# Issue order and gating of the opening loads in an eight-core hybrid attention layer

## The diff under test

On GpSimd's queue the small load of the sample tokens (`xsT`) and the two masks go behind x tile 1. Tile 2 waits for the lead unit V of tile 0, tile 3 for the lead unit Q of tile 1, and tile t from 4 on for unit RQ of tile t - 2 (before: t - 3). On SyncE's queue the second table of cosines and sines (`cs[1]`) and the two small sample constants wait until x tile 0 has landed. Nothing is computed differently.

```diff
     def pool_main(e):
-        e.dma_start(out=xsT, in_=d_xsT.rearrange("p (k n) -> p k n", k=8)).then_inc(m_xs.sem, 16)
         e.dma_start(out=wR, in_=d_wR.rearrange("p (k f) -> p k f", k=8)).then_inc(m_wR.sem, 16)
         for t in range(8):
-            if t >= 4:
-                e.wait_ge(m_un.sem, m_un.at[("RQ", 0, t - 3, 0)])
+            if t == 2:
+                e.wait_ge(m_un.sem, m_un.at[("V", 0, 0, 0)])
+            elif t == 3:
+                e.wait_ge(m_un.sem, m_un.at[("Q", 0, 1, 0)])
+            elif t >= 4:
+                e.wait_ge(m_un.sem, m_un.at[("RQ", 0, t - 2, 0)])
             e.dma_start(out=xT[:, t], in_=d_xT[t].rearrange("p (k f) -> p k f", k=8)).then_inc(m_xT[t].sem, 16)
             if t == 0:
                 e.dma_start(out=wA[0], in_=d_wA[0].rearrange("p (k f) -> p k f", k=8)).then_inc(m_wA[0].sem, 16)
                 e.dma_start(out=eye, in_=dc["eye"][:, :]).then_inc(m_eye.sem, 16)
-            if t == 2:
+            if t == 1:
+                e.dma_start(out=xsT, in_=d_xsT.rearrange("p (k n) -> p k n", k=8)).then_inc(m_xs.sem, 16)
                 e.dma_start(out=maskT, in_=dc["maskT"][:, :]).then_inc(m_masks.sem, 16)
                 e.dma_start(out=maskD, in_=dc["maskD"][:, :]).then_inc(m_masks.sem, 16)
...
     def sp_main(e):
         e.dma_start(out=esink[:], in_=d_sinkp[:, :]).then_inc(m_const.sem, 16)
-        for t in range(2):
-            e.dma_start(out=cs[t][:, :], in_=dc["CS"][:, t * 512:(t + 1) * 512]).then_inc(m_cs[t].sem, 16)
+        e.dma_start(out=cs[0][:, :], in_=dc["CS"][:, 0:512]).then_inc(m_cs[0].sem, 16)
         for n in range(2):
             e.dma_start(out=ktab[n].rearrange("p x r f -> p (x r f)"), in_=dc["ktab"][KU[n][2]]).then_inc(m_kt[n].sem, 16)
+        e.wait_ge(m_xT[0].sem, 16)
+        e.dma_start(out=cs[1][:, :], in_=dc["CS"][:, 512:1024]).then_inc(m_cs[1].sem, 16)
```

## The program it belongs to

```python
h = jnp.einsum('bsd,de->bse', x, w_in)
qa, ka, va, ga, qb, kb, vb, gb = jnp.split(h, SPLIT_IDX, axis=-1)
qa = _rope(qa, pos); ka = _rope(ka, pos)          # first 16 of 64 features of each head
...
for _, d in ((128, 1), (512, 4), (2048, 16)):
    m, den, o = _band_partial(_dilate(qa, d), _dilate(ka, d), _dilate(va, d))
    parts.append(...)
oa = _merge(parts)
...
mix = concat([oa * silu(ga), ob * silu(gb)])
y = layer_norm(ALPHA * x + mix @ w_o)
```

## The kernel as it stood

| | before |
|---|---|
| time, median of 3 runs | 1106.76 us (1106.56 to 1108.24) |
| profiled execution, time / span of its slowest core | 1102.24 us / 1100.7 us |
| spans of the 8 cores | 1080.3 to 1100.7 us |
| busy share: PE, DVE, ACT | 77%, 60%, 52% |
| DMA share of core 7 in 17-30, 30-42, 42-54, 54-70, 70-110 us | 1.04, 0.99, 0.84, 0.67, 0.69 |
| PE busy in the 12 us from 42 to 54, over the 8 cores | 0.66 to 4.96 us |
| start of RQ of tiles 5, 6, 7 on PE (core 7) | 100.29, 107.39, 114.35 us |

### Its profile

The page is one execution under the profiler, slowest core; times in us unless marked ns, Lnnn a source line. Parts: engine busy times, 40 slices in busy tenths (PEclk is TensorE's granted clock), DMA queues, the critical chain, the costliest instruction groups (busy, mean ns, idle before and its releaser), DMA issues.

```text
span 1100.7 us, 24781 instructions; the slowest of 8 cores (1080.3 to 1100.7 us)
## 1 busy us (share of the span) xinstructions
PE 850.8 (77%) x8788; PEld 491.3 (45%) x8788; DVE 655.0 (60%) x1314; ACT 571.8 (52%) x902; POOL 50.7 (5%) x78
## 2 busy tenths in 40 slices
PE   3488679769698798787787877888888778678775
PEld 2254436536456456463554543434443434243332
DVE  1145455756766667666464553465756677696686
ACT  0244247536556565575666446465645455455563
POOL 2000000210001010100000000000000000000000
PEclk9799979879989899897796888999999998999898
DMA  9976541677745666553431234124232545332333
GB/s 151 162 137 130 124 92 20 103 129 131 164 88 84 133 131 154 106 98 87 100 110 20 56 66 149 46 67 131 86 103 85 143 128 138 92 129 76 113 119 133
DMA packets 132211, 118.64 MB, mean 108 GB/s; under 512 B 60556, under 2 KB 113564, under 8 KB 130172
## 3 DMA queue, kind: packets, MB, share of 16 engines
q1 hardware_dynamic: 101468, 92.19, 29.7%
q0 software_dynamic: 30624, 24.88, 17.4%
HBM read 107.35 MB, written 33.64 MB: 128 GB/s over the span
## 4 chain that ended last, share of the span: by engine, by line
PE 45%; DVE 16%; ACT 13%; issue 12%; DMA 10%; SPq 3%; DVEq 1%; ACTq 0%; POOL 0%; POOLq 0%
PE ps_u L843 15%; PE ps_u L855 9%; PE ps_u L850 6%; PE ps_o L915 5%; PE scores L879 4%; ACT arena L1043 3%; PE ps_d L931 3%; ACT arena L1085 2%; DVE arena L1398 2%; DMA arena<-arena 2%; DMA t_v<-arena 2%; DMA arena<-wA 2%; DVE arena L1358 2%; DMA pkva<-arena 2%; ACT arena L1122 1%
## 5 line engine op out<-in xcount | busy, mean ns | idle before, releaser
L843 PE MATMUL ps_u<-xT_sb,arena 128*128 128x512 bf16 x1024 | 269.3, 411 | 53.6 <-DMA xT_sb<-xT 17.0
L1043 ACT ACTIVATE arena<-scores 128x1024 bf16<-128x1024 f32 (+1 forms) x236 | 239.9, 1020 | 123.7 <-PE scores L879 122.5
L1358 DVE TENSOR_TENSOR arena<-arena 128x1024 bf16<-128x1024 bf16 (+1 forms) x236 | 161.0, 683 | 147.4 <-ACT arena L1043 145.0
L855 PE MATMUL ps_u<-arena,xT_sb 128*128 128x128 bf16 x2560 | 174.6, 232 | 51.3 <-DVE arena L1184 35.2
L855 PEld LDWEIGHTS ps_u<-arena,xT_sb 128*128 128x128 bf16 x2560 | 162.4, 105 | 64.9 <-issue 61.9
L843 PEld LDWEIGHTS ps_u<-xT_sb,arena 128*128 128x128 bf16 x1024 | 98.3, 104 | 180.9 <-issue 98.9
L850 PE MATMUL ps_u<-arena 128*128 128x512 bf16 x512 | 123.9, 388 | 38.4 <-ACT arena L1017 12.7
L915 PE MATMUL ps_o<-arena 128*64 128x128 bf16 (+1 forms) x1616 | 103.7, 246 | 47.6 <-DVE arena L1358 28.5
L879 PE MATMUL scores<-arena 64*128 64x128 bf16 (+1 forms) x1616 | 112.1, 257 | 18.0 <-DMA arena<-arena 12.1
L915 PEld LDWEIGHTS ps_o<-arena 128*64 128x64 bf16 x1616 | 57.4, 115 | 116.5 <-issue 111.2
L931 PE MATMUL ps_d<-arena 128*64 128x256 bf16 (+2 forms) x904 | 99.6, 296 | 1.7
(11 more groups left out here) (147 smaller groups left out, 751.0 us busy)
## 6 DMA issues: line engine op xcount, KB each, us to landing
arena<-ca SPq DMA_DIRECT2D x48, 256.0 KB, 5.6
arena<-x SPq DMA_DIRECT2D x21, 512.0 KB, 5.1
y<-arena SPq DMA_DIRECT2D x21, 512.0 KB, 3.2
xT_sb<-xT POOLq DMA_DIRECT2D x8, 1024.0 KB, 16.6
pkva<-arena SPq DMA_DIRECT2D x32, 256.0 KB, 3.5
arena<-t_v SPq DMA_DIRECT2D x15, 512.0 KB, 5.9
arena<-ca POOLq DMA_DIRECT2D x48, 128.0 KB, 6.1
xT_sb<-x SPq DMA_DIRECT2D x11, 512.0 KB, 5.2
```

Of the source, the lines that this page charges most:

```text
L843: mm = e.matmul(bank[:, :], lhsT=w[:, kc, c:c + 128], rhs=rhs, start=(kc == 0), stop=(kc == 7))
L855: mm = e.matmul(bank[:, r * 128:(r + 1) * 128], lhsT=xT[:, T, kc, r * 128:(r + 1) * 128], rhs=w[:, kc, c:c + 128], start=(kc == 0), stop=( ...
L1043: e.activation(out=pT[i % 2][:, :, lo:], in_=scores[i % 2][:, :, lo:], func=AF.Exp, scale=0.125).then_inc(m_ex.sem, 1)
L1358: e.tensor_tensor(out=p, in0=p, in1=m, op=ALU.mult).then_inc(m_mk.sem, 1)
```

## Measured

New time over old: 0.9896, so faster.

| | before | with the change |
|---|---|---|
| first set of runs, median | 1107.5 us (1106.56 to 1109.52, 4 runs) | 1095.17 us (1093.23 to 1101.44, 4 runs) |
| ratio, 95% interval | | 0.9896 [0.9854, 0.9939] |
| a later set of runs, median | 1097.59 us (19 runs) | 1095.28 us (10 runs) |
| ratio, 95% interval | | 0.9984 [0.9955, 1.0014] |
| profiled execution (first set), time / span of its slowest core | 1102.24 / 1100.7 us (core 7) | 1095.53 / 1094.0 us (core 0) |

What follows compares the result with a forecast made beforehand. Taken as bound by transfers where the change acts: 9 to 12 us gained, up to 1.5 more, less 1 to 3 (tile 2) and 0 to 2 (tile 7), about 8.5 us; 1098 us predicted, within 1092 to 1106.

Steps and rivals of the forecast that it cites:

- The first wait: TensorE's 12.05 us idle ahead of the first scores: rows land at about 41 us, idle falls to 0 to 3, gaining 9 to 12.
- Tile 2 late: x tile 2, issued at about 28 us and needed at about 42, may arrive late, costing 1 to 3 us.
- Tile 7 late: x tile 7, issued after RQ of tile 5 (102.2 us) and needed 12.2 us later, may cost 0 to 2 us.
- Most of it should reach the end: Behind 54 us TensorE is busiest with unchanged work, so most of the gain of about 8.5 us should reach the end.
- slow case: Gated tiles take 16.6 us, tiles 2 and 7 stall TensorE, rows and later loads collide: about 1111 us; chance of slower 0.07.
- The sum of the forecast: Whole kernel: gains at the wait before the first scores less costs of tiles 2 and 7, about 8.5 us gained.

## Looking back

### Why the direction was right and the size partly luck

**The cause.** Before the change TensorE stood idle for 7.0 to 12.2 us ahead of the first attention scores, on every core, because the rotated query rows (four small DMAs) ran beside x tiles 2, 3 and 4, 3 MB in SBUF that nobody needed yet: issued from 30.64 to 34.68 us on core 7, they landed at 52.93. With the change they landed at 39.75 there, and the first mask product on DVE (the first attention step's) starts at 44.9 us instead of 53.7, in the mean of the 8 cores. With the waits ahead of tiles 2 and 3 put in alone it started at 45.7; with only tiles 4 to 7 bound to a later unit it started at 47.5; with everything but the waits ahead of tiles 2 and 3, at 49.2. All of these transfers crowd the same stretch, and either way of emptying it shortens the wait; the reordered small loads gave nothing that these runs can see. At the end about 3 to 5 us of the gain are left in the mean of the cores; a good part of the rest was given back by the fourth attention step, where the held-back tiles delayed the rows and stores of tile 1. The Trainium skill, page "DMA: Bandwidth & Descriptors", section "Issuing engines are not separate DMA queues", says that DMAs started by different engines end up on the same 16 DMA engines and interleave. The traces agree: loads issued by GpSimd slowed stores issued by SyncE, on one core 15.78 us for 128 KB beside two x tiles against 2.98 us for the same size 19 us later.

**The first wait, forecast gain 9 to 12 us.** Right. The rows were forecast to land at about 41 us and landed at 39.4 to 41.4 on the 8 cores. The 12.05 us of idle on core 7 became nothing and on core 0 the 9.68 us became 1.24; the first projection behind it took 1.89 us instead of 3.34, as forecast. The granted clock of the stretch from 42 to 54 us, a mean over time at the upper level (2.4 GHz) and at the lower one (1.2 GHz), was between 0.55 and 0.77 on the 8 cores with TensorE busy for 0.7 to 5.0 us of it, and between 0.86 and 0.93 with TensorE busy for 8.6 to 9.6. Not all of this is won: behind the new wait the clock of 54 to 70 us was 0.68 on core 0, against 0.85 before.

**Tile 2 late, forecast cost 1 to 3 us.** It cost nothing: the tile left at 28.64 us on core 7, and its first projection at 42.13 us waited 0.59 us, for a PSUM bank and not for the tile. The 16.6 us that the forecast took for a tile's landing was the median of tiles that had queued behind each other; this tile took 10.81.

**Tile 7 late, forecast cost 0 to 2 us.** The place was right and the victim wrong. Tile 7 and the second weight set left within 0.6 us of each other, and the last table of cosines, 256 KB behind them, kept DVE waiting for 2.85 to 5.22 us on all eight cores. With the weights held back until the last rotary projection this wait was gone on every core, and the 16th mask product came at 121.6 instead of 125.0 us. The change profiled once more has 123.0 there, so the size of this cost is uncertain.

**"Most of it should reach the end."** This is the step that failed. Of the 8.8 us at the first mask product 4.4 were left at the fourth and 3.8 at the last; the 1.5 at the 16th lies within what two executions differ by. The forecast had counted the transfers that the gates take out of the first stretch; what they meet where they are put stood only in its slow case and not in its sum. Tiles 3 and 4 met the query rows and the V store of tile 1. These rows were issued 8 to 12 us earlier than before, and landed at 56.75 us in the mean of the 8 cores, against 57.04 before. ScalarE then waited 2.74 to 8.03 us for the stores of tile 1's query rows, on all eight cores, ahead of the exponent of the fourth attention step. With tile 4 held back further this wait was under 0.9 us on every core and the fourth mask product came at 58.4 instead of 62.9 us, which shows it. The wait comes through one line of the program: the second copy of Q waits for the stores of the tile before, which use the other of two buffers. A semaphore for each buffer might take the wait away without moving a load; that was not tried. The sum of the forecast (8.5 us) came close to the gain measured first (12.3 us) only because this missing term and the draw of the slowest core went opposite ways.

**How large the gain is.** In the first set the slowest core gained 12.3 us. Timed again with more runs it gained 2.3 us (1097.59 to 1095.28, ratio 0.9984, interval 0.9955 to 1.0014), while the mean of all cores' spans fell from 1087.8 to 1083.1 us, 4.7 us with a standard error of 0.8. The two profiled executions of the first set differ by 3.2 us in it (1088.9 and 1085.7) and by 3.8 us at the last mask product. So the change is worth some 3 to 5 us to a core, 0.3 to 0.5%; the rest of the first 12 us isn't an effect that could be found again. Much of even this may be had with less: with only tiles 4 to 7 bound to the later unit, timed in the same set, the median was 1095.62 us and the mean span 1085.3, 2.5 us below before with a standard error of 0.9. What the waits ahead of tiles 2 and 3 add at the end is 2.2 us of mean span, with a standard error of 1.0, and nothing that can be seen in the time of the slowest core. The slowest of 8 cores varies: its time with the kernel before had a standard deviation of 3.0 to 3.7 us. Part of that is drawn between the 25th and the 57th mask product, where the spread of the cores grows from 2.6 to 5.7 us before the change and from 2.2 to 5.4 after. There the copy of K waits for the previous K store to land. ScalarE's waits for that store from 225 to 300 us (us in total, times, longest), first core 7 of the kernel before, its slowest, then its core 4, 19 us faster:

```profile
ACT arena L973 <- DMA pkva<-arena: 5.1, 1, 5.1
```

```profile
ACT arena L973 <- DMA pkva<-arena: 2.8, 2, 1.5
```

After the change the three slowest cores had one such wait of 4.1 to 4.9 us each, the others none above 2.5. That these waits make the slowest core is read from the traces and was not tried. Why the kernel before took 1107.5 us in the first set and 1101.7 and 1097.6 us in the later ones stays open; the two later sets, at least, ran on different chips.

**The slow case, which came true elsewhere.** The forecast's way to the slow side was that late tiles and rows collide again further on. With only the waits ahead of tiles 2 and 3, and tiles 4 to 7 bound as before, it happened in full: three tiles went out between 44.08 and 47.28 us, the fourth mask product came at 70.3 us instead of 67.3, and the kernel took 1104.45 us against 1101.71, ratio 1.0031 [1.0001, 1.0061].

### What to carry to other kernels

A gate on a bulk load takes its bytes out of one stretch and puts them into another: list the small transfers that the path waits for (stores through DRAM, row copies, tables) in both stretches, and bind the bulk load behind them, not to the compute unit that happens to end there. Three times here the bytes that were moved met the next small transfer, and holding tile 4 or the second weights back further only shifted the wait. Ask also which wait the program sets tighter than its buffers need, and try the smallest form of a change beside the whole: here one number gave a time that the whole change did not beat. For a time that is the slowest of 8 cores, compare the mean of the cores' spans at milestones too, since a shift of 4 us is lost in the draw of the slowest core.

### What the runs showed of the hardware that was not expected

A small store beside bulk loads pays far more than its size: on core 0 with the change 128 KB took 12.56 us beside x tiles 1 and 2, 15.78 us beside tiles 3 and 4 and behind a table of 256 KB of its own queue, and 2.98 us at 61.91 us. Much of it went with the order of issue: with the change the store of tile 1 took 1.75 to 3.64 us on the five cores where it was issued ahead of tile 3, and 9.45 to 15.78 on the three where tile 3 was ahead, by 0.1 us on one of them. A store of 512 KB took 4.14 to 6.67 us on the 8 cores with the change and 8.23 to 12.50 with a weight load of 1 MB issued 7 to 9 us ahead of it; but in the kernel before, with no such load at that place, it took up to 9.75, so other traffic counts too. And a single load of 1 MB is enough to hold the small ones up: binding tiles 4 to 7 to later units, of which only tile 4 had left (at 33.6 us) before the first scores, brought the first mask product to 47.5 us. That is 6.2 us ahead of the kernel before, profiled on another occasion, where the whole change gave 8.8 and, in the same set as this run, 9.6.
